# Attention score pairs issued among the last projection's row products, and the conditioning matrix's last third cut in two

## The chip, the cores and the metric

The kernel runs on one core of a Trainium2 chip. The metric is device time in microseconds (us), median over runs. Engines are named as in the profile: PE is the matrix engine (PEld its weight loads), DVE the vector engine, ACT the scalar engine, POOL the general-purpose engine, SP the engine whose queue issues every weight transfer. Each engine works through its own list of instructions strictly in the order in which it was written, and waits on semaphores that the others raise.

## The reference, cut to what matters

One inference step of a two-layer trunk over 384 tokens (128 context tokens, 256 latent tokens), model width 1024.

```python
def layer_step(x, mod, n1, n2, ...):
    sh1, sc1, g1, sh2, sc2, g2 = jnp.split(mod, 6, axis=-1)
    o, new = mix_layer(modulate(rmsnorm(x, n1), sh1, sc1), ...)   # attention A, attention B, state space C, w_out
    x = x + g1 * o
    x = x + g2 * hier_moe(modulate(rmsnorm(x, n2), sh2, sc2), ...) # 16 experts, top 2 of the best group
    return x, new

def reference(...):
    for l in range(DEPTH):                                        # DEPTH = 2
        mod_ctx = (jax.nn.silu(c_ctx) @ w_ada[l] + b_ada[l])      # w_ada[l]: 1024 x 6144
        xp, new = layer_step(xp, mod_ctx, *lw, None)
        mod_lat = (jax.nn.silu(c) @ w_ada[l] + b_ada[l])
        xs, _ = layer_step(xs, mod_lat, *lw, cache)
```

`mod` is what the text calls the conditioning: six groups of 1024 numbers. The last of them, `g2`, multiplies the experts' sum and is needed only at a layer's very end; `sc2` scales the input of the router and the experts; `g1` and `sh2` are needed in and behind the output projection.

In `mix_layer`, every block of 128 queries has four heads in attention A (windowed, with a sink) and four in attention B; the kernel works on them in pairs, 12 pairs (`PAIRS`) to a layer. The first four pairs are the context block's (128 keys), the other eight the latent blocks' (384 keys).

## The kernel before

**Stages.** A layer runs through: norm, the input projection (convolution inputs `xbc`, then the rows of q, k, v and z in six parts, `rows p m` for part p and token tile m), the state space (`ssm_in`, `seg`, `ssm_y`, `ssm_off`) woven between the rows, the heads (12 pairs), the output projection (`wout`), the second norm with the router, the experts, and the scatter back. `layer_steps(l)` writes one list of steps for a layer. PE, ACT and DVE each walk the same list and do their own part of each step, so the place of a step in the list fixes its place on all three.

**Parts 4 and 5 of the rows** make z. `rows 5 m` is the second half of the reduction: 12 matmuls of 128x512 for each tile m, after which ACT copies z out (L1726). Behind the three of them come `ssm_y 2` and `silu_z`; ACT has to change its function table for the silu and change it back.

**Heads.** `head_steps` writes the pipeline of a pair v: `scores v` (PE products at L1211, L1217, L1225; DVE maximum at L2352; ACT exponential at L1796), `scale v` one slot later (DVE reciprocal and product, L2376, L2379), `turn v` two slots later (PE transposes at L1235, ACT copies at L1812), then `values` for two pairs at a time (PE L1250, DVE copy L2387). The results of the exponential overlay `hT`, eight pair halves at a time. `ssm_off 1` and `ssm_off 2` (PE L1191, DVE L2337 and L2343) finish the state space for the two latent tiles and stand among the first pairs, with `turn_qk 2`, the transposes of the last tile's q and k (PE L1106). `gate`, `gate_norm` (ACT L1817) and `gate_scale` (DVE L2413) follow among the later pairs. At the end `turn_mix` (PE L1260) transposes the state space's output, ACT and DVE split it into two parts (L1829, L2401), and `wout` can begin (PE L1280).

**Conditioning pieces.** `("ada", l, t, k)` is a product of the two conditioning columns (32 columns wide, 128 rows deep, chunk k) with a piece of `w_ada`: 128 rows by 2048 columns, 1 MB, for third t of the matrix. PE does it as four matmuls of 512 columns, one for each quarter of the array (L725); the profile shows each fp32 matmul as two instructions, so a piece is eight. When eight pieces of a third are summed up, ACT copies the bank to `ada_rows` (L1470), PE transposes it in four pieces (`ada_turn`, L738), and DVE adds the bias into `mods` (L1907). The pieces need nothing but their transfer, and so they are strewn over the heads as work for PE; 16 of a layer's pieces belong to thirds 1 and 2. In layer 1 four of them come before the rows. Layer 0 also does the eight pieces of layer 1's third 0 (`ahead`), behind the router.

**Banks.** PSUM has eight banks. `fill` hands banks 0 to 6 out in turn and makes PE wait until the bank's last reader is through; bank 7 is the conditioning's own.

**Weights** come through a ring of eight 1 MB slots, in the order of the list `pieces`, which is derived from the steps. From the first `late` piece on only five slots (3 to 7) are used, since the others share their memory with `splits`. A load waits on SP until the former piece of its slot is used, and the loads behind it wait with it.

**Router.** Behind the last `router` product DVE copies the logits' sums (`raw`, L2452), PE turns them (`logits`, L1327), DVE picks the groups (L2465 to L2476), PE ranks the tokens (`rank`, L1339 to L1343), DVE writes the selection matrices (L2108) and PE gathers (L894). In layer 0 two conditioning pieces stand ahead of `hrow 0 1`, two behind `rank`; in layer 1 there are none, and products without use (L746) keep PE at work.

Of the kernel before, what the change touches and what calls it, by code (L numbers as in the profile page):

```python
# [49 lines left out]
FIRST_FOLD = 3  # L50
UNREAD = (10, 4, 2, 4, 3)
# [177 lines left out]

def layer_steps(l):  # L230


    ada = [("ada", l, t, k) for t in (1, 2) for k in range(KD)]
# [20 lines left out]
    at = heads.index(("scores", 2))  # L254
    heads[at:at] = [("turn_qk", 2)]
    rest = ada[burst:8] + [("ada_turn", l, 1)] + ada[8:14]
# [9 lines left out]
    s += ada[14:15] + [("o_split",)] + ada[15:] + [("wsplit", 1), ("wout",), ("router", KD - 3)]  # L266
    s += [("norm", 1), ("router", KD - 2)] + [("hrow", m, 0) for m in range(TILES)] + [("router", KD - 1)] + ahead[:2]
    s += [("raw",), ("hrow", 0, 1), ("token",), ("hrow", 1, 1), ("logits",)] + [("hshift", m, 0) for m in range(TILES)] + [("hrow", 2, 1)]
# [11 lines left out]
    if ahead:  # L280
        at = experts.index(("gua", 0, 3))
        experts[at:at] = [("ada_turn", l + 1, 0)]
# [7 lines left out]
def build(nc, a, a_out):  # L290
# [82 lines left out]
    with ExitStack() as ctx:  # L373
# [340 lines left out]
        def _(pe):  # L714
            ident = c_("ident")

            def ada(l, t, k):
# [6 lines left out]
                for q in range(4):  # L724
                    last = pe.matmul(psum[32 * q:32 * q + 32, 7, :], silu_c[:, k, :], w[:, q * 512:(q + 1) * 512],  # L725
                                     start=first_one, stop=(k == KD - 1), skip_group_check=True,
                                     tile_position=(0, 32 * q))
                if k == KD - 1:
# [5 lines left out]
            def ada_turn(l, t):  # L734
                pe.wait_ge(*taken(("ada", l, t)))
                pe.wait_ge(*fill(("adaT", l, t), 7))
                for i in range(4):
# [88 lines left out]
            def shift(l):  # L826
# [9 lines left out]
                last.then_inc(*filled(key))  # L836

# [144 lines left out]
            for l in range(DEPTH):  # L982
                for step in STEPS[l]:
# [211 lines left out]
                    elif kind == "scores":  # L1195
# [8 lines left out]
                        for kv in range(NKV):  # L1204
                            pe.wait_ge(*fill(("scores", l, 2 * v + kv)))
# [1435 lines left out]
```

## Time and profile before

| | |
|---|---|
| median of 3 runs | 774.62 us (773.35 to 775.12) |
| the profiled execution's own time | 772.99 us |
| its span, first to last instruction | 771.1 us |
| TensorE clock granted, mean | 0.996 |
| PE busy | 745.3 us, 97% of the span |
| DVE busy | 581.1 us, 75% |
| ACT busy | 506.7 us, 66% |

The span is 1.9 us short of the execution's own time, which holds what lies before the first and behind the last instruction. Busy time of PE is taken from modelled ends of pipelined matmuls, so that a gap of a few tenths can be hidden in it; a row that merges several instructions shows the time from the first one's start to the last one's end.

### The profile page before, as it was taken

Reading aid. Unit: us, or ns where it says so; the run is one execution under the profiler, and the core shown is the slowest. Engines: PE = TensorE matmul, PEld = TensorE weight load, DVE = VectorE, ACT = ScalarE, POOL = GpSimd, SP = SyncE. Lnnn points to the kernel's source line nnn. Section 1 sums busy time; section 2 is a strip of 40 time slices with the busy share of each in tenths; the row PEclk is TensorE's granted clock in tenths of the full one; section 3 lists DMA queues with packets and bytes.
Section 4 is the critical chain, followed back from the end, with each engine's and each line's share of the span. In section 5 each row is a group of like instructions: output and inputs, shape, how many; then the busy total and the mean of one; then the engine's idle time right before and its main releaser. Section 6 shows DMA issues by size and latency. Waiting matters only on the chain.

```text
span 771.1 us, 11078 instructions
## 1 busy us (share of the span) xinstructions
PE 745.3 (97%) x4068; PEld 580.2 (75%) x4068; DVE 581.1 (75%) x964; ACT 506.7 (66%) x842; POOL 50.4 (7%) x36
## 2 busy tenths in 40 slices
PE   9999999899999999999999999988999999999994
PEld 6557877458967888888878888845798888888884
DVE  4258386987566899999878746789767799998965
ACT  3048693484457877877655778457556787777854
POOL 0001342000000000000000134200000000000000
PEclk9999999999999999999999999999999999999998
DMA  9963034977338999999854203095831289999902
GB/s 350 423 273 110 14 123 153 425 269 299 110 117 357 365 363 365 376 368 346 332 221 179 82 27 130 9 400 201 318 119 56 70 329 381 373 365 369 377 27 85
DMA packets 34062, 186.22 MB, mean 241 GB/s; under 512 B 5200, under 2 KB 6608, under 8 KB 17104
## 3 DMA queue, kind: packets, MB, share of 16 engines
q1 hardware_dynamic: 34000, 185.42, 63.4%
q8 instruction: 35, 0.57, 0.3%
q14 instruction: 27, 0.22, 0.1%
HBM read 182.79 MB, written 2.62 MB: 240 GB/s over the span
## 4 chain that ended last, share of the span: by engine, by line
PE 76%; DVE 10%; ACT 7%; issue 4%; DMA 2%; SPq 1%; DVEq 0%; ACTq 0%
PE psum L916 23%; PE psum L945 12%; PE psum L1078 12%; PE psum L1280 5%; PE psum L1043 4%; PE psum L894 3%; PE psum L725 3%; PE psum L977 3%; DMA ring<-in_first 2%; DVE att L2352 1%; PE psum L1250 1%; PE psum L1148 1%; ACT split L1484 1%; PE psum L929 1%; PE psum L1162 1%
## 5 line engine op out<-in xcount | busy, mean ns | idle before, releaser
L2141 DVE TENSOR_TENSOR split<-ring,split 128x2048 fp32r<-128x2048 f32 x96 | 219.7, 2290 | 23.3 <-ACT split L1619 21.8
L1619 ACT CAST split<-ring 128x2048 fp32r<-128x2048 f32 x96 | 183.5, 1912 | 21.3 <-PE psum L945 14.7
L916 PE MATMUL psum<-split,y_hi 128*128 128x512 f32 x512 | 161.0, 395 | 0.0
L916 PEld LDWEIGHTS psum<-split,y_hi 128*128 128x128 f32 x512 | 93.6, 188 | 18.2
L916 PE MATMUL psum<-split,y_lo 128*128 128x512 f32 x256 | 100.1, 391 | 0.0
L1078 PE MATMUL psum<-ring_r,hT_hi 128*128 128x512 f32 x216 | 73.2, 393 | 0.0
L945 PE MATMUL psum<-split,hidT 128*128 128x512 f32 x256 | 69.6, 394 | 0.0
L945 PEld LDWEIGHTS psum<-split,hidT 128*128 128x128 f32 x256 | 47.3, 188 | 12.4 <-DVE hidT_lo L2146 2.7
L916 PEld LDWEIGHTS psum<-split,y_lo 128*128 128x128 f32 x256 | 48.0, 188 | 10.2
L2583 POOL TENSOR_TENSOR ud<-const,da_hi 128x1024 fp32r<-128x1024 f32 x12 | 27.3, 2293 | 390.6 <-DVE da_lo L2242 383.1
L1078 PEld LDWEIGHTS psum<-ring_r,hT_hi 128*128 128x128 f32 x216 | 40.0, 188 | 9.0 <-issue 0.8
L1796 ACT ACTIVATE hT<-psum,att 128x384 f32<-128x384 f32 (+1 forms) x48 | 24.0, 506 | 26.2 <-DVE att L2362 18.9
L725 PE MATMUL psum<-ring,silu_c 128*32 128x512 f32 x320 | 39.5, 600 | 0.4 <-DMA ring<-in_w_ada 0.4
L945 PE MATMUL psum<-split,hidT_lo 128*128 128x512 f32 x128 | 39.5, 390 | 0.0
L1526 ACT ACTIVATE row<-xT 128x384 f32<-128x384 f32 x40 | 20.4, 520 | 26.7 <-DVE xT L2052 24.4
L2052 DVE SCALAR_TENSOR_TENSOR xT<-psum,mods,xT 128x128 f32<-128x128 f32 x64 | 23.5, 412 | 17.7 <-PE psum L1280 14.3
L1043 PE MATMUL psum<-hT,ring 128*128 128x384 f32 x96 | 35.6, 503 | 0.7 <-DVE hT L2005 0.7
L1280 PE MATMUL psum<-m_hi,split 128*128 128x384 f32 x128 | 34.9, 338 | 0.0
L1280 PE MATMUL psum<-o_hi,split 128*128 128x384 f32 x128 | 34.0, 336 | 0.0
L1625 ACT CAST hidT<-psum 128x256 fp32r<-128x256 f32 x32 | 11.9, 372 | 29.0 <-PE psum L929 29.0
L1508 ACT ACTIVATE ud<-const,da_lo 128x128 fp32r<-128x128 f32 x96 | 28.7, 389 | 1.1 <-DVE da_lo L2242 1.0
L1078 PE MATMUL psum<-w_hi,hT_hi 128*128 128x512 f32 x72 | 28.2, 391 | 0.4 <-DVE dtw L2212 0.4
(326 smaller groups left out, 1444.0 us busy)
## 6 DMA issues: line engine op xcount, KB each, us to landing
ring<-in_w_gu SPq DMA_DIRECT2D x64, 1024.0 KB, 5.6
ring<-in_w_ada SPq DMA_DIRECT2D x40, 1024.0 KB, 6.9
ring<-in_w_down SPq DMA_DIRECT2D x32, 1024.0 KB, 5.6
ring<-in_w_rows SPq DMA_DIRECT2D x12, 1024.0 KB, 5.1
ring<-in_w_out SPq DMA_DIRECT2D x8, 1024.0 KB, 5.3
ring<-in_first SPq DMA_DIRECT2D x7, 1024.0 KB, 17.1
ring<-in_w_xbc SPq DMA_DIRECT2D x8, 800.0 KB, 8.2
par<-in_par SPq DMA_DIRECT2D x1, 1728.0 KB, 15.9
```

The costliest lines, as they stand in the source:

```text
L725: last = pe.matmul(psum[32 * q:32 * q + 32, 7, :], silu_c[:, k, :], w[:, q * 512:(q + 1) * 512], start=first_one, stop=(k == KD - 1), skip ...
L916: last = pe.matmul(dst, x[:, g, t, :], w[:, j, :], start=(t == 0 and i == 0), stop=(t == KD - 1 and i == 2))
L945: last = pe.matmul(psum[:, b, :], x, w[:, half * 512:(half + 1) * 512], start=(e % EPG == 0 and i == 0), stop=(e % EPG == EPG - 1 and i == ...
L1043: last = pe.matmul(bank(("xbc", l, c))[:, 0:TOK], w[:, kk, c * P:(c + 1) * P], hT[:, k, :], start=(k == 0), stop=(k == KD - 1))
L1078: last = pe.matmul(dst, x[:, k, tok], w[:, j, :], start=(k == 0 and i == 0), stop=(k == KD - 1 and i == 2))
L1280: last = pe.matmul(dst[:, 0:TOK], w[:, k, cols], x[:, k, :], start=(part == 1 and k == 0 and i == 0), stop=(part == 0 and k == 3 and i == 2))
L1508: ins = act.activation(ud[:, 1, d, h, :], c_(tri), ACT.Copy, scale=da_lo[:, m, SH * d + h:SH * d + h + 1])
L1619: act.copy(splits[unit_split(n)][:, 0, :], slot(key)).then_inc(raised("whi", l, p), 1)
L1796: act.activation(probs[:, u % 8, 0:w], src[:, 0:w], ACT.Exp, bias=att[:, 1, u:u + 1], scale=SCALE, accum_out=att[:, 2, u:u + 1]).then_inc( ...
L2052: ins = stt(xT[:, c, part], src[:, part], mods[:, l, gate + c, j:j + 1], xT[:, c, part], ALU.mult, ALU.add)
L2141: tt(lo, slot(unit_key(l, p, n)), hi.bitcast(F32), ALU.subtract).then_inc(raised("wlo", l, p), 1)
L2583: ins = tt(ud[:, 0, d, :, :], c_(tri).unsqueeze(1).to_broadcast((P, SH, P)), da_hi[:, m, 8 * d:8 * d + 8].bitcast(F32).unsqueeze(2).to_bro ...
```

## The change

- **Score pairs.** The first five head steps, `scores 0`, `scores 1`, `scale 0`, `scores 2`, `scale 1`, go between and behind the three `rows 5 m`, ahead of `ssm_y 2`. Their six banks are given by hand (`early_bank`): four that the transposes of tile 1 and the segment sums have left, then two of z's own. `ssm_off 1` and `turn_qk 2` now stand ahead of `scores 3`, `ssm_off 2` ahead of `scores 4`. One conditioning piece is left between `ssm_y 2` and the next head step in both layers (before: three in layer 0, two in layer 1).
- **Pieces.** The last third is cut in two: t = 2 is `sc2` alone, t = 3 is `g2` alone. A piece of either is 256 rows by 1024 columns, 1 MB as before; PE does it as eight matmuls of 256 columns, and there are four pieces to each. The turn of each is two transposes.
- **Places.** All of t = 2 stays ahead of `wout`, one piece in the heads and three around `o_split`. The four of t = 3 leave the heads. In layer 0 they stand inside `wout`: behind columns 6 and 7 of its third unit and columns 4 and 5 of its fourth, with the turn behind the last `router` and ahead of `hrow 0 1`; layer 1's first two `ahead` pieces move behind `hrow 1 1`. In layer 1 one stands in `wout`, two ahead of `hrow 0 1`, one ahead of `logits`, and the turn is among the experts, ahead of expert 3.
- **Slots.** `late` now begins with `scores 4` in place of `scores 0`; the loads follow the new order of steps.

```diff
+EARLY_HEADS = 5
...
+def last_piece(t):
+    return KD - 1 if t < 2 else KD // 2 - 1
+
+IN_WOUT = ({(2, KD - 2): 0, (2, KD - 1): 1, (3, 4): 2, (3, 5): 3}, {(2, KD - 2): 0})
...
-    ada = [("ada", l, t, k) for t in (1, 2) for k in range(KD)]
+    ada = [("ada", l, t, k) for t in (1, 2, 3) for k in range(last_piece(t) + 1)]
...
-    s += [("rows", 5, m) for m in range(TILES)] + [("ssm_y", 2), ("silu_z",)]
-    burst = 6 if l else 3
+    heads = head_steps()
+    early_heads, heads = heads[0:EARLY_HEADS], heads[EARLY_HEADS:]
+    s += [("rows", 5, 0)] + early_heads[0:1] + [("rows", 5, 1)] + early_heads[1:3] + [("rows", 5, 2)] + early_heads[3:]
+    s += [("ssm_y", 2), ("silu_z",)]
+    burst = early + 1
     s += ada[early:burst]
-    heads = head_steps()
-    at = heads.index(("scores", 2))
-    heads[at:at] = [("ssm_off", 1)]
     at = heads.index(("scores", 3))
+    heads[at:at] = [("ssm_off", 1), ("turn_qk", 2)]
+    at = heads.index(("scores", 4))
     heads[at:at] = [("ssm_off", 2)]
...
-    rest = ada[burst:8] + [("ada_turn", l, 1)] + ada[8:14]
+    rest = ada[burst:8] + [("ada_turn", l, 1)] + ada[8:10]
...
-    s += ada[14:15] + [("o_split",)] + ada[15:] + [("wsplit", 1), ("wout",), ("router", KD - 3)]
-    s += [("norm", 1), ("router", KD - 2)] + [("hrow", m, 0) for m in range(TILES)] + [("router", KD - 1)] + ahead[:2]
-    s += [("raw",), ("hrow", 0, 1), ("token",), ("hrow", 1, 1), ("logits",)] + ...
+    s += ada[10:11] + [("o_split",)] + ada[11:12] + [("wsplit", 1), ("wout",), ("router", KD - 3)]
+    s += [("norm", 1), ("router", KD - 2)] + [("hrow", m, 0) for m in range(TILES)] + [("router", KD - 1)]
+    s += ada[13:15] if l else [("ada_turn", l, 3)]
+    s += [("raw",), ("hrow", 0, 1), ("token",), ("hrow", 1, 1)] + (ada[15:] if l else ahead[:2])
+    s += [("logits",)] + ...
...
-    if ahead:
-        at = experts.index(("gua", 0, 3))
-        experts[at:at] = [("ada_turn", l + 1, 0)]
+    at = experts.index(("gua", 0, 3))
+    experts[at:at] = [("ada_turn", l + 1, 0) if ahead else ("ada_turn", l, 3)]
...
-            if s == ("scores", 0):
+            if s == ("scores", 4):
                 first_late = len(pieces)
...
-                pieces += [("wout", l, i) for i in (2, 3)]
+                pieces += [("wout", l, i) for i in (2, 3)] + [("ada", l, 3, k) for k in IN_WOUT[l].values()]
...
+                    for i in range(2):
+                        for q in range(4):
+                            at = D * i + 256 * q
+                            last = pe.matmul(psum[32 * q:32 * q + 32, 7, 0:256], silu_c[:, 2 * k + i, :], w[:, at:at + 256],
+                                             start=(k == 0 and i == 0), stop=(k == last_piece(t) and i == 1),
+                                             skip_group_check=True, tile_position=(0, 32 * q))
...
+            def early_bank(l, u):
+                z_banks = [uses["row", l, m, 2][0] for m in range(TILES)]
+                spare = [b % 7 for b in range(z_banks[-1] + 1, z_banks[-1] + 8) if b % 7 not in z_banks]
+                return (spare + z_banks[0:2])[u]
...
-                            pe.wait_ge(*fill(("scores", l, 2 * v + kv)))
+                            pe.wait_ge(*fill(("scores", l, 2 * v + kv), early_bank(l, 2 * v + kv) if v < 3 else None))
+                        if v == 2:
+                            turn[0] = early_bank(l, 0) - 1
...
+                                if (n, c) in IN_WOUT[l]:
+                                    ada(l, 3, IN_WOUT[l][n, c])
...
+                        src = a["w_ada"][l, 2 * k * P:(2 * k + 2) * P, (t + 2) * D:(t + 3) * D].rearrange("(i p) n -> p i n", p=P)
```

The steps from z's rows to the fourth pair in layer 0, as the lists give them (`ada t k` is a piece):

```
before: rows 5 0, rows 5 1, rows 5 2, ssm_y 2, silu_z, ada 1 0, ada 1 1, ada 1 2, scores 0, scores 1, scale 0,
        ada 1 3, ssm_off 1, turn_qk 2, scores 2, ada 1 4, scale 1, turn 0, ssm_off 2, ada 1 5, scores 3, scale 2, turn 1
after:  rows 5 0, scores 0, rows 5 1, scores 1, scale 0, rows 5 2, scores 2, scale 1, ssm_y 2, silu_z, ada 1 0, turn 0,
        ssm_off 1, turn_qk 2, scores 3, ada 1 1, scale 2, turn 1, ssm_off 2, ada 1 2, scores 4, scale 3, turn 2
```

## Rows read from the trace of the kernel before

**Rows 1.** The page's first part: busy time, share of the span, instructions.

```profile
PE 745.3 (97%) x4068; PEld 580.2 (75%) x4068; DVE 581.1 (75%) x964; ACT 506.7 (66%) x842; POOL 50.4 (7%) x36
```

**Rows 2.** Windows `ssm_y 2` to `wout`: length; busy of PE, PEld, DVE, ACT, POOL; clock; DMA.

```profile
128.67:179.03 50.36, 46.92 (x388) 25.14 (x386) 39.48 (x114) 34.17 (x99) 0.00 (x0) 1.00 0.87 336
500.16:548.55 48.39, 43.40 (x355) 24.56 (x353) 39.29 (x114) 33.87 (x99) 0.00 (x0) 1.00 0.75 283
```

**Rows 3.** Windows from DVE's `ssm_off 1` to the end of `scale 11`, both layers.

```profile
137.06:170.90 33.84, 30.40 (x247) 16.15 (x246) 30.31 (x92) 21.41 (x76) 0.00 (x0) 1.00 0.90 353
507.69:540.63 32.94, 28.01 (x224) 15.96 (x222) 30.11 (x92) 21.33 (x76) 0.00 (x0) 1.00 0.73 277
```

**Rows 4.** Timeline of DVE, layer 1's first pairs: start, duration, instruction, [idle before <-releaser].

```profile
502.16 0.69 DVE L2312 TENSOR_TENSOR y<-psum,yx 128x512 f32<-128x512 f32 x1 [4.72 <-PE psum L1162]
...
503.65 0.42 DVE L2328 TENSOR_TENSOR hin<-psum,hin 128x256 f32<-128x256 f32 x1
504.94 0.49 DVE L2352 TENSOR_REDUCE att<-psum 128x1 f32<-128x128 f32 x2 [0.87 <-PE psum L1211]
...
510.52 0.49 DVE L2352 TENSOR_REDUCE att<-psum 128x1 f32<-128x128 f32 x2
...
511.95 1.28 DVE L2337 TENSOR_TENSOR tmp<-psum,ex 128x512 f32<-128x512 f32 x2
```

**Rows 5.** Timeline of DVE, layer 0: the ends of `prep 2` and of `ssm_y 2`.

```profile
125.35 0.56 DVE L2094 TENSOR_TENSOR row<-tmp 128x384 f32<-128x384 f32 x1
130.68 0.69 DVE L2312 TENSOR_TENSOR y<-psum,yx 128x512 f32<-128x512 f32 x1 [4.77 <-PE psum L1162]
```

**Rows 6.** Timeline of ACT, layer 0: silu's two table loads, the exponential of `scores 9`.

```profile
129.56 1.28 ACT L1782 ACT_TABLE_LOAD   x1
...
132.35 1.28 ACT L1783 ACT_TABLE_LOAD   x1
...
163.66 0.56 ACT L1796 ACTIVATE hT<-psum,att 128x384 f32<-128x384 f32 x1
```

**Rows 7.** Timeline of PE: a 256-column piece of layer 0's start, 512-column pieces, one score pair.

```profile
25.91 1.07 PE L795 MATMUL psum<-ring,silu_c 128*32 128x256 f32 x16
...
131.08 2.78 PE L725 MATMUL psum<-ring,silu_c 128*32 128x512 f32 x24
...
137.31 0.49 PE L1211 MATMUL psum<-qkT 64*128 64x128 f32 x4
137.73 1.06 PE L725 MATMUL psum<-ring,silu_c 128*32 128x512 f32 x8
```

**Rows 8.** Weight loads of those 256-column pieces: duration min/median/max (ns).

```profile
L795 PEld LDWEIGHTS psum<-ring,silu_c x128: 106/109/110, 9.3 to 49.4; 128*32 128x32 f32 x128
```

**Rows 9.** Timeline of PE, layer 0: `wout`'s wait, pieces and `logits` behind the router, gather.

```profile
204.59 0.44 PE L845 MATMUL psum<-x_hi,wr_x 128*128 128x384 f32 x1 [0.80 <-DVE x_lo L2063]
...
220.75 1.92 PE L725 MATMUL psum<-ring,silu_c 128*32 128x512 f32 x16
224.44 0.74 PE L1327 MATMUL psum<-pcol,lgT 128*128 128x20 f32 x6
```

**Rows 10.** Timeline of PE, layer 1, the same place: `hrow 0 1`, `logits`, gather.

```profile
590.19 0.60 PE L1303 MATMUL psum<-const,aT 128*128 128x128 f32 x4
...
591.97 0.74 PE L1327 MATMUL psum<-pcol,lgT 128*128 128x20 f32 x6
...
597.69 3.02 PE L894 MATMUL psum<-sel,h_hi 128*128 128x512 f32 x12 [0.62 <-DVE rt L2549]
```

**Rows 11.** The page's DMA issues: count, size of one, median us to landing.

```profile
ring<-in_w_down SPq DMA_DIRECT2D x32, 1024.0 KB, 5.6
```

**Rows 12.** Timelines, layer 1: DVE's last split of `w_out`; ACT's first expert split, next squares.

```profile
568.85 2.29 DVE L2030 TENSOR_TENSOR split<-ring,split 128x2048 fp32r<-128x2048 f32 x1 [1.28 <-ACT split L1484]
...
576.93 1.91 ACT L1619 CAST split<-ring 128x2048 fp32r<-128x2048 f32 x1 [5.17 <-PE psum L1280]
580.10 0.53 ACT L1526 ACTIVATE row<-xT 128x384 f32<-128x384 f32 x1 [1.26 <-DVE xT L2052]
```

More of the change, by code:

```diff
@@ L265, in layer_steps @@
     s[at:at] = [("turn_mix",)]
-    s += ada[14:15] + [("o_split",)] + ada[15:] + [("wsplit", 1), ("wout",), ("router", KD - 3)]
-    s += [("norm", 1), ("router", KD - 2)] + [("hrow", m, 0) for m in range(TILES)] + [("router", KD - 1)] + ahead[:2]
-    s += [("raw",), ("hrow", 0, 1), ("token",), ("hrow", 1, 1), ("logits",)] + [("hshift", m, 0) for m in range(TILES)] + [("hrow", 2, 1)]
+    s += ada[10:11] + [("o_split",)] + ada[11:12] + [("wsplit", 1), ("wout",), ("router", KD - 3)]
+    s += [("norm", 1), ("router", KD - 2)] + [("hrow", m, 0) for m in range(TILES)] + [("router", KD - 1)]
+    s += ada[13:15] if l else [("ada_turn", l, 3)]
+    s += [("raw",), ("hrow", 0, 1), ("token",), ("hrow", 1, 1)] + (ada[15:] if l else ahead[:2])
+    s += [("logits",)] + [("hshift", m, 0) for m in range(TILES)] + [("hrow", 2, 1)]
     s += [("h_hi", m, 0) for m in range(TILES)] + [("shares",), ("h_lo", 0, 0), ("rank",)] + [("hshift", m, 1) for m in range(TILES)]
@@ L723, in ada @@
                     pe.wait_ge(*fill(key, 7))
[L724 to L728, printed above, removed]
+                if t < 2:
+                    for q in range(4):
+                        last = pe.matmul(psum[32 * q:32 * q + 32, 7, :], silu_c[:, k, :], w[:, q * 512:(q + 1) * 512],
+                                         start=first_one, stop=(k == KD - 1), skip_group_check=True,
+                                         tile_position=(0, 32 * q))
+                else:
+                    for i in range(2):
+                        for q in range(4):
+                            at = D * i + 256 * q
+                            last = pe.matmul(psum[32 * q:32 * q + 32, 7, 0:256], silu_c[:, 2 * k + i, :], w[:, at:at + 256],
+                                             start=(k == 0 and i == 0), stop=(k == last_piece(t) and i == 1),
+                                             skip_group_check=True, tile_position=(0, 32 * q))
+                if k == last_piece(t):
                     last.then_inc(*filled(key))
@@ L736, in ada_turn @@
                 pe.wait_ge(*fill(("adaT", l, t), 7))
-                for i in range(4):
+                for i in range(4 if t < 2 else 2):
                     last = pe.transpose(psum[:, 7, i * P:(i + 1) * P], ada_rows[:, i * P:(i + 1) * P], ident)
@@ L1383, in load @@
                     t, k = at
-                    src = a["w_ada"][l, k * P:(k + 1) * P, t * PIECE:(t + 1) * PIECE]
+                    if t < 2:
+                        src = a["w_ada"][l, k * P:(k + 1) * P, t * PIECE:(t + 1) * PIECE]
+                    else:
+                        src = a["w_ada"][l, 2 * k * P:(2 * k + 2) * P, (t + 2) * D:(t + 3) * D].rearrange("(i p) n -> p i n", p=P)
+                        dst = dst.rearrange("p (i n) -> p i n", i=2)
                 elif kind == "xbc":
@@ L1468, in ada @@
                 act.wait_ge(*full(key))
-                src = bank(key)
-                act.copy(ada_rows, src).then_inc(*was_read(key))
+                n = 512 if t < 2 else 256
+                act.copy(ada_rows[:, 0:n], bank(key)[:, 0:n]).then_inc(*was_read(key))
             def out_hi(l, n):
@@ L1662, in _ @@
                                         split_win(0, p)
-                    elif kind == "ada" and arg[2] == KD - 1:
+                    elif kind == "ada" and arg[2] == last_piece(arg[1]) or kind == "ada_turn" and arg == (0, 3):
                         ada(arg[0], arg[1])
@@ L1903, in ada @@
                 dve.wait_ge(*full(key))
-                src = bank(key).rearrange("p (i q j) -> p q i j", i=4, q=4)[:, :, :, 0:2]
-                bias = pcol[:, l * N_PROW + R_BADA + 16 * t:l * N_PROW + R_BADA + 16 * (t + 1)]
-                tt(mods[:, l, 16 * t:16 * (t + 1), :].rearrange("p (q i) j -> p q i j", q=4), src,
-                   bias.rearrange("p (q i) -> p q i", q=4).unsqueeze(3).to_broadcast((P, 4, 4, 2)), ALU.add).then_inc(*was_read(key))
+                n = 4 if t < 2 else 2
+                at = 4 * n * t if t < 2 else (t + 2) * KD
+                src = bank(key)[:, 0:n * P].rearrange("p (i q j) -> p q i j", i=n, q=4)[:, :, :, 0:2]
+                bias = pcol[:, l * N_PROW + R_BADA + at:l * N_PROW + R_BADA + at + 4 * n]
+                tt(mods[:, l, at:at + 4 * n, :].rearrange("p (q i) j -> p q i j", q=4), src,
+                   bias.rearrange("p (q i) -> p q i", q=4).unsqueeze(3).to_broadcast((P, 4, n, 2)), ALU.add).then_inc(*was_read(key))
                 dve.wait_ge(*taken(key))
-                if t != 1:
+                if t in (0, 2):
                     n = t // 2
```

2 lines of the change are left out of this document (removed).

## Prediction

> **What bounds the kernel now.** I read the page's busy times first: PE is at work for 97% of the span [rows 1], so a change that takes away no work can give back only PE's gaps, some 26 us in all. Then the windows of the stage that the change rearranges, from the last state-space product to the output projection. PE is idle there for 50.36 - 46.92 = 3.4 us in layer 0 and 48.39 - 43.40 = 5.0 us in layer 1 [rows 2]. To see who holds PE up I took the same view of the part between the first `ssm_off` on DVE and its last `scale`: DVE is busy 30.3 of 33.8 us and 30.1 of 32.9 us, and what is left is mostly the step from one dependent instruction to the next [rows 3]. The heads are a chain on DVE, and PE's pieces fill the holes under it. DVE on the other hand stands still for 4.7 us just ahead, while PE does the last rows of z [rows 4, 5], and for 0.87 us more until the first scores come [rows 4].
>
> **The change, term by term.** The sum counts from the profiled execution, 772.99 us (span 771.1 and 1.9 around it); the median of the runs shown is 774.62, 1.6 us above, and the forecast is given against that. A measurement of this kernel tells apart about 0.2%, 1.55 us.
>
> *Early pairs.* One pair takes PE 137.73 - 137.31 = 0.42 us [rows 7], three take 1.26. They are put where PE has no gap, so `ssm_y 2` starts 1.2 to 1.3 us later and the same time leaves the heads: nothing on PE's sum. What DVE does for pairs 0 to 2 (two maxima and their biases, two `scale`s) runs between the end of `prep 2`, 125.9 in layer 0, and `ssm_y 2`, 130.7 plus 1.2 [rows 5]. It is about 4.0 us, since the part of it from 504.94 to 507.69 is 2.75 with 0.3 of waiting, and the part from 510.52 to 511.95 is 1.43 [rows 3, 4]. So it fits with some 0.5 us to spare. ACT's z copies now stand between these exponentials, but PE asks for the first two z banks only behind `rows 5 2`, more than a microsecond after their copies.
>
> The function tables: the exponentials of pairs 0 to 2 come ahead of silu and run in the table that is in place; silu and its two loads still block ACT for 132.35 + 1.28 - 129.56 = 4.1 us [rows 6], now some 2 us later. Behind them stands `turn 0`'s copy, which PE's `scores 3` needs for a bank. By my count it comes free about a microsecond before DVE is done with `ssm_off 1`, so I cost this at nothing.
>
> *DVE's chain.* In layer 1 `ssm_y 2` on DVE ends at 503.65 + 0.42 + 1.2 = 505.3 [rows 4]. PE's `ssm_off 1` waits for exactly that, and DVE gets its first bank some half a microsecond on, at 505.8 in place of 507.69: 1.9 us earlier. In layer 0 the same count gives 134.3 in place of 137.06 [rows 3]: 2.8 us, since there PE did three pieces ahead of the first pair (131.08 to 133.79, 2.7 us [rows 7]). Then `scores 2` and `scale 1` no longer stand in the chain: 1.43 us in each layer. The chain's own waits I take as partly gone: layer 0 has most of them where PE was late with a piece or a turn, 0.8 us back; layer 1, 0.5. One stays, and may grow: ACT's `gate_norm` is followed by the exponential of `scores 9` (at 163.66 [rows 6]) and `scale` waits for it; in layer 0 the copy of the conditioning rows now stands there too. Together 5.0 us in layer 0 and 3.8 in layer 1, bounds 3.0 to 6.0 and 2.5 to 5.0. Behind the last `scale` the order is as it was: turns, values, three pieces, `wout`.
>
> *Can PE follow?* In layer 0 the stage holds 46.9 us of PE's work; without four pieces and the pairs it is 46.9 - 4 - 1.2 = 41.7, and the new length is 50.4 - 5.0 - 1.2 = 44.2. PE keeps 2.5 us of gaps, in layer 1 about 5. It can.
>
> *The four pieces that leave* must be paid elsewhere, each 2.78 / 3 = 0.93 us in a row and 1.07 alone [rows 7]; I take 1.0. Half-width ones cost the same: layer 0's opening already does 256-column ones, sixteen instructions in 1.07 us, as long as eight of 512 columns [rows 7]. Their transfers, 256 stretches of 4 KB, are cut as the experts' down weights are, which land in 5.6 us [rows 11].
> Layer 0: four in `wout`, +4.0; the first fills the 0.80 us for which PE waits on DVE's `x_lo` [rows 9]; two transposes fewer, -0.15: +3.05. Behind the router the new turn, +0.35 and 0.1 for ACT's copy, ahead of `logits`: +0.45. The two `ahead` pieces only change places ahead of `logits`.
> Layer 1: one in `wout` in the same gap, +0.05. Three now stand between the router and `logits`, and there is no gap to take them: `logits` starts 591.97 - 590.19 = 1.8 us behind the router and everything to the gather at 597.69 hangs on it through DVE [rows 10]. Layer 0 shows the price: with two pieces it is 224.44 - 220.75 = 3.7 us [rows 9], 1.9 more. Three cost 2.85. The gap of 0.62 ahead of the gather [rows 10] is no cover, as it lies behind DVE's chain and moves with it. The turn among the experts +0.2.
>
> *Loads.* Layer 1's first gate weights now take the last `w_out` load's slot, which comes free at 568.85 + 2.29 = 571.1. ACT wants them at 576.9, a load lands in 5.6 us [rows 11], and ACT waits for 1.26 us behind that split [rows 12]: nothing, at worst 1 us. The five loads behind it come before the experts' second unit is split. Layer 0's order keeps its distances.
>
> **Sum.** Layer 0: -5.0 + 3.05 + 0.45 = -1.5. Layer 1: -3.8 + 0.05 + 2.85 + 0.2 = -0.7. Together -2.2 us: 770.8 for the profiled execution, 772.4 against the median.
>
> **What the Trainium skill says against it.** A lone piece takes 1.07 us and one in a row 0.93 [rows 7]. The Trainium skill (TensorEngine Tiling (Array Packing), Key Properties) says that changing the tiling mode drains the engine; pieces alone between full products in `wout` pay that, and the rows agree with 0.14 us each, which my 1.0 half holds: by the rule the sum would be 0.4 us worse.
> The same page (Instruction Overhead) gives each matmul about 60 cycles: by it, as an estimate at 2.4 GHz, the eight instructions more in a half-width piece would cost 0.2 us, 3.2 us in all, and the sum would be 1.0 us slower; the piece of 1.07 us in rows 7 doesn't bear it out, and rival D works the mechanism out from rows.
>
> **Rivals.**
> A. *More gain.* Layer 1's three pieces take the place of the products without use and the short waits behind the router, and cost nothing. For: PE does nothing of use for 2 us there. Against: they stand ahead of `logits`, on the chain. It gives 2.85 more: 769.6.
> B. *No change.* What DVE wins at the start of the heads is lost again in the middle: ACT's squares and the copies behind them set the pace from `scores 9` on in both layers, so that the stage shortens by 1.2 us less in each. For: the exponential at 163.66 followed directly on the squares [rows 6]. Against: ACT is busy only 21.4 of 33.8 us there [rows 3]. -2.2 + 2.4 = +0.2: 774.8.
> C. *Slower.* `ssm_y 2` now stands behind `scale 1` in DVE's queue; that needs the exponential of pair 1, which stands on ACT behind z's copy, and `scores 2` needs PE's last row. If `scale 1` ends 0.5 us later than counted, every further microsecond moves `ssm_y 2`, PE's `ssm_off 1` and DVE's chain in both layers. From 1.1 us on, past the spare 0.5, the gain is gone; if the chain starts no earlier than before, 2.8 + 1.9 = 4.7 us are lost: 777.1. For: three engines in turn with 0.5 us to spare. Against: each of the steps is under a microsecond and DVE has 4.7 us.
> D. *Slower.* Half-width pieces cost more, since their sixteen weight loads of 109 ns [rows 8] run one behind another: 16 x 0.109 = 1.74 us in place of 1.0, for sixteen such pieces +11.8: 784. Against: the sixteen of 1.07 us in rows 7, which are the same shape.
>
> **Chances.** The forecast 0.51, A 0.13, B 0.17, C 0.15, D 0.04. The forecast's own range, by the bounds of the chain's gain and of a lone piece, is 769.8 to 775.0, so part of it lies within 0.2%. Faster by more than 0.2% (below 773.07): three quarters of the forecast and all of A, with a little of B, 0.55. Within: the rest of the forecast, most of B, 0.27. Slower: C, D, little else, 0.18. The range: 768.8 to 776.2, from A a little beyond its time to most of C.
>
> **What would show it.** The last row of z and `ssm_y 2` 1.2 us later on PE. DVE's 4.7 us of waiting ahead of `ssm_y 2` filled, and `ssm_off 1` on DVE 4.5 us behind PE's start of `ssm_y 2` (before: 8.4 and 7.5). `ssm_y 2` to `wout` 44.2 and 43.4 us long. No wait of PE at the third router product. `logits` 4.6 us behind the router in layer 1. PE's time between router and gather longer by 2.9 us there and by half a microsecond in layer 0. Wrong would be: a wait of DVE ahead of `ssm_y 2` that ends on ACT, a wait of PE at `scores 3` of more than a microsecond, a piece of 1.7 us, or a wait of ACT for the first gate weights.

## Result and the profile after

The changed kernel takes 775.0 us (median of 14 runs, 773.9 to 776.67), the kernel before 772.94 beside it: a ratio of 1.002, 95% interval 1.0012 to 1.0029. It became slower by 0.2% where 0.3% faster was forecast. The two medians lie 2.1 us apart and the ratio says 1.5: nine of the 14 times of the kernel before lie between 772.29 and 773.35 and five between 774.62 and 775.12, so that its median falls into the lower group. The profiled execution took 776.67 us with a span of 774.9.

The windows from `ssm_y 2` to `wout` in the changed kernel, and from DVE's first `ssm_off 1` to the end of the last `scale`; columns as in [rows 2]:

```profile
130.89:175.82 44.93, 42.66 (x376) 24.68 (x374) 37.07 (x102) 31.93 (x89) 0.00 (x0) 1.00 0.76 282
504.09:548.69 44.60, 38.67 (x344) 24.20 (x343) 37.07 (x102) 31.94 (x89) 0.00 (x0) 1.00 0.58 214
136.21:167.89 31.68, 29.63 (x246) 16.42 (x246) 28.74 (x84) 21.06 (x73) 0.00 (x0) 1.00 0.76 280
509.41:540.75 31.34, 25.64 (x214) 15.95 (x214) 28.74 (x84) 21.06 (x73) 0.00 (x0) 1.00 0.57 215
```

The stage did become shorter, 50.36 to 44.93 and 48.39 to 44.60 us. But part of that stands ahead of it now: `ssm_y 2` starts later. And in layer 1 PE is idle for 5.9 us of the 44.60, where it was idle for 5.0 us [rows 2]: much of the room that the four pieces left stays empty. Counted from the first product of `rows 5 0`, which no edit moves, to the first product of `wout`, the gain is 58.64 - 55.01 = 3.6 us in layer 0 and 56.67 - 54.69 = 2.0 us in layer 1 (differences of starts in the timelines).

Where the start went is seen on PE, at layer 0's first early pair:

```profile
120.81 0.71 PE L1101 MATMUL psum<-ring_r,hT_hi 128*128 128x512 f32 x2
...
123.42 0.39 PE L1101 MATMUL psum<-ring_r,hT_lo 128*128 128x512 f32 x1
123.74 0.49 PE L1236 MATMUL psum<-qkT 64*128 64x128 f32 x4
124.16 0.73 PE L1101 MATMUL psum<-ring_r,hT_hi 128*128 128x512 f32 x2
```

Row products start 0.23 us apart; this last one is followed 0.32 us later by the pair, and the next two products are recorded with 0.73 in place of 0.62. This last part is not the pair's alone: the two products behind the six 128-row transposes of `turn_qk 1` are recorded with 0.71 as well, at 120.81. From the first product of `rows 5 0` to `ssm_y 2` it was 8.28 us in both layers and is 10.08 and 10.09: 1.81 for three pairs, 0.60 each, not 0.42.

And on DVE, layer 1, the same place as [rows 4]:

```profile
500.82 0.49 DVE L2385 TENSOR_REDUCE att<-psum 128x1 f32<-128x128 f32 x2 [0.47 <-PE psum L1236]
...
504.19 0.49 DVE L2385 TENSOR_REDUCE att<-psum 128x1 f32<-128x128 f32 x2 [1.66 <-PE psum L1236]
...
506.20 0.69 DVE L2345 TENSOR_TENSOR y<-psum,yx 128x512 f32<-128x512 f32 x1 [0.49 <-PE psum L1185]
506.80 0.84 DVE L2354 TENSOR_TENSOR hin<-par,ex 64x256 f32<-64x256 f32 x2
507.68 0.42 DVE L2361 TENSOR_TENSOR hin<-psum,hin 128x256 f32<-128x256 f32 x1
509.41 1.29 DVE L2370 TENSOR_TENSOR tmp<-psum,ex 128x512 f32<-128x512 f32 x2 [1.31 <-PE psum L1214]
510.80 1.42 DVE L2376 TENSOR_TENSOR y<-y,tmp 128x512 f32<-128x512 f32 x2
```

The 4.72 us of waiting are filled down to 0.47 + 1.66 + 0.49, as forecast. But a wait of 1.31 us now stands between `hin` and `ssm_off 1`: before, pairs 0 and 1 lay ready on DVE while PE made that product, and covered it. The product's length could be read then. On PE, layer 1, in the kernel before and in the changed one:

```profile
504.97 0.70 PE L1191 MATMUL psum<-par,xbc 64*128 64x256 f32 x4
505.40 0.70 PE L1191 MATMUL psum<-hin,xbc 64*128 64x256 f32 x4
506.03 1.06 PE L725 MATMUL psum<-ring,silu_c 128*32 128x512 f32 x8
```

```profile
508.20 0.71 PE L1214 MATMUL psum<-par,xbc 64*128 64x256 f32 x4 [0.17 <-issue]
508.71 0.63 PE L1214 MATMUL psum<-hin,xbc 64*128 64x256 f32 x4
509.28 0.87 PE L1129 MATMUL psum<-const,row 128*128 128x128 f32 x6
```

It takes 1.06 us before (504.97 to 506.03) and 1.08 now. The list has a `par` and a `hin` product for the first bank and then the same for the second; the rows show the `par` products of both banks and then the `hin` products of both. The two banks fill side by side, and the first is not ready sooner. `ssm_off 1` on DVE comes 5.32 us behind the start of `ssm_y 2`, in both layers; 4.5 was forecast.

The moved pieces on PE: the four in layer 0's `wout`, then layer 1's three behind the router ([rows 9] and [rows 10] before):

```profile
200.32 1.07 PE L743 MATMUL psum<-ring,silu_c 128*32 128x256 f32 x16
...
203.97 1.07 PE L743 MATMUL psum<-ring,silu_c 128*32 128x256 f32 x16
...
207.62 1.07 PE L743 MATMUL psum<-ring,silu_c 128*32 128x256 f32 x16
...
210.91 1.07 PE L743 MATMUL psum<-ring,silu_c 128*32 128x256 f32 x16
```

```profile
590.34 1.93 PE L743 MATMUL psum<-ring,silu_c 128*32 128x256 f32 x32
592.21 0.66 PE L1330 MATMUL psum<-const,aT 128*128 128x128 f32 x4
...
594.13 1.07 PE L743 MATMUL psum<-ring,silu_c 128*32 128x256 f32 x16
595.13 0.85 PE L1354 MATMUL psum<-pcol,lgT 128*128 128x20 f32 x6
...
600.95 0.50 PE L917 MATMUL psum<-sel,h_hi 128*128 128x512 f32 x1 [0.61 <-DVE rt L2582]
```

Each half-width piece takes the 1.07 us of [rows 7]. The 0.80 us of waiting at the router product in `wout` are gone. The 0.61 ahead of the gather is still there: the three pieces are paid in full.

ACT's first expert split starts at 577.00, ended by PE and not by a load, as before [rows 12]:

```profile
577.00 1.91 ACT L1650 CAST split<-ring 128x2048 fp32r<-128x2048 f32 x1 [5.30 <-PE psum L1305]
```

One stretch of this profile does not follow from the edits alone. In layer 0, behind the router, the granted clock is 1.00 up to 228 us and then, in windows of 2 us of PE alone:

```profile
228.00:230.00 2.00, 2.00 (x12) 0.65 0.99 418
230.00:232.00 2.00, 2.00 (x12) 0.50 0.38 160
```

0.50 is the lower level, 1.2 GHz. The two `ahead` pieces there take 3.01 us in place of 1.92 [rows 9]. Of the five kernels below and here with this order of work there, two were profiled with the fall (the changed kernel and e3_l1old) and three without; of the seven with the order of before, none with it. Without it the stretch from the router to the gather takes 10.06 us, not 11.67, so it cost 1.6 us. Whether the new order makes the fall more likely is open.

### The profile page after: what moved, and what is told of

The parts are those of the page before. It is cut to its first block, busy times and chain, and to the rows that moved or that the text cites. A ratio compares the mean times of both kernels' runs of the same rounds, so it can differ in the third digit from the quotient of the medians.

```text
span 774.9 us, 11344 instructions
## 1 busy us (share of the span) xinstructions
PE 750.0 (97%) x4196; PEld 584.1 (75%) x4196; DVE 581.2 (75%) x966; ACT 507.0 (65%) x844; POOL 50.4 (7%) x36
## 4 chain that ended last, share of the span: by engine, by line
PE 80%; DVE 9%; ACT 4%; issue 3%; DMA 2%; SPq 1%; DVEq 0%; ACTq 0%
PE psum L939 23%; PE psum L1101 12%; PE psum L968 11%; PE psum L1305 9%; PE psum L1066 4%; PE psum L917 3%; PE psum L1000 3%; DMA ring<-in_first 2%; PE psum L743 2%; DVE att L2385 1%; PE psum L736 1%; DVE hT L2412 1%; PE psum L1171 1%; PE psum L1185 1%; PE psum L1275 1%
## 5 line engine op out<-in xcount | busy, mean ns | idle before, releaser
L1101 PE MATMUL psum<-ring_r,hT_lo 128*128 128x512 f32 x72 | 28.2, 391 | 0.0
```

What stands on the lines that cost most here:

```text
L1101: last = pe.matmul(dst, x[:, k, tok], w[:, j, :], start=(k == 0 and i == 0), stop=(k == KD - 1 and i == 2))
```

## Experiments

Ten kernels were run in three rounds, each beside the kernel before. A ratio is against the kernel before in the same round (medians 773.58 for e1 to e3b, 773.31 for e4 to e8, 773.47 for c3 and c4), not against the 772.94 of the first row, and like the one above it need not be the quotient of two medians. The stages are differences of starts in the timelines of one profiled execution each: **heads** from the first product of `rows 5 0` to the first of `wout`, **wout** from there to the end of the last router product, **gate** from there to the gather. An asterisk marks a stage in which the granted clock fell to 0.50 in that profile.

| kernel | median us | ratio (95%) | L0 heads | wout | gate | L1 heads | wout | gate |
|---|---|---|---|---|---|---|---|---|
| before | 772.94 | 1 | 58.64 | 41.79 | 9.65 | 56.67 | 41.81 | 7.33 |
| changed | 775.0 | 1.002 (1.0012-1.0029) | 55.01 | 45.22 | 11.67* | 54.69 | 41.72 | 10.54 |
| e1_pairs | 771.59 | 0.9963 (0.9949-0.9978) | 56.71 | 41.83 | 9.64 | 57.01* | 41.85 | 7.33 |
| e2_pieces | 779.92 | 1.0084 (1.0067-1.0101) | 57.47 | 45.24 | 10.07 | 56.89* | 41.76 | 10.55 |
| e3_l1old | 774.48 | 1.0004 (0.9992-1.0016) | 55.03 | 45.24 | 11.67* | 56.01 | 41.84 | 7.34 |
| e3b_l0old | 772.75 | 0.9986 (0.9975-0.9997) | 56.71 | 41.83 | 9.64 | 55.29* | 41.76 | 10.55 |
| e4_group | 773.88 | 1.0006 (0.9996-1.0016) | 54.59 | 45.21 | 10.06 | 54.25 | 41.77 | 10.54 |
| e5_three | 774.52 | 1.002 (1.0009-1.0031) | 55.23 | 45.21 | 10.06 | 54.27 | 41.75 | 10.55 |
| e7_three_pairs | 773.49 | 0.9999 (0.9988-1.0009) | 56.90 | 41.83 | 9.64 | 58.56* | 41.82 | 7.33 |
| e8_late_turn | 772.97 | 0.9988 (0.9978-0.9999) | 57.58 | 41.82 | 9.65 | 58.41* | 41.82 | 7.33 |
| c4_lone | 769.5 | 0.9951 (0.9937-0.9964) | 56.72 | 41.83 | 9.63 | 54.80 | 41.81 | 7.33 |
| c3_group | 768.45 | 0.9934 (0.992-0.9947) | 56.30 | 41.81 | 9.63 | 54.38 | 41.79 | 7.33 |

### Which half, which layer

Two switches by layer were put into the changed kernel: `HALVED` for the pieces (False: all full width, at the places of before) and `EARLY` for the pairs (5 head steps early as changed, 0 none).

```diff
-    ada = [("ada", l, t, k) for t in (1, 2, 3) for k in range(last_piece(t) + 1)]
+    ada = [("ada", l, t, k) for t in ((1, 2, 3) if HALVED[l] else (1, 2)) for k in range(last_piece(l, t) + 1)]
...
-    early_heads, heads = heads[0:EARLY_HEADS], heads[EARLY_HEADS:]
+    early_heads, heads = heads[0:EARLY[l]], heads[EARLY[l]:]
```

e1_pairs has `EARLY = (5, 5)` and `HALVED = (False, False)`; e2_pieces `(0, 0)` and `(True, True)`; e3_l1old `(5, 5)` and `(True, False)`; e3b_l0old `(5, 5)` and `(False, True)`.

> Early score pairs in both layers, but all sixteen conditioning pieces of the layer full width and where they were before: none in the output projection or behind the router. Theory 1 (the heads shorten by less than forecast, about 3.6 us in layer 0 and 2.0 in layer 1, and the four pieces cost their full price where they now stand, 3.4 + 0.6 and 3.1 + 0.5): the four pieces go back into the heads, 3.7 us of PE work each, where PE stands still for about 2 us in layer 0 and 5 in layer 1. So layer 0 keeps some 2.0 us of its gain, layer 1 some 1.7, and the kernel takes 769.2 us, faster than both. Theory 2 (the loss is TensorE's lower granted clock behind layer 0's router, everything else as forecast): that stretch is as before, full clock, 1.7 us better than the changed kernel, and no more: 773.3. Theory 3 (half-width pieces and their cut loads cost it): none are left, 773 or below, but no shorter wout stage than the number of pieces gives.

> The other half alone: expert gate's conditioning pieces halved in width and moved as in the changed kernel, but no score pair ahead of the last state-space product. Theory 1: the heads are a chain on DVE, so that taking four pieces out of them frees at most 1 us in layer 1 and 1.5 in layer 0, while wout and the router stage pay 3.4 + 0.6 and 3.1 + 0.5: about 5 us slower than before, 778. Theory 2: the clock falls here too, since the stretch behind the router is the same: 1.7 us, and the rest is as forecast: 774 to 775. Theory 3: slower by 3 or more too, but with pieces longer than 1.07 us or ACT waiting for loads in the trace.

> The changed kernel with layer 1's pieces as they were before (full width, all in and ahead of the heads); layer 0 as changed; pairs early in both. Theory 1: layer 1 gets back 3.1 us between router and gather and 0.5 among the experts, and loses at most 1 us in the heads, which have 5 us of holes: 2.6 us below the changed kernel, 772.4. Theory 2: the clock behind layer 0's router falls as before, so nothing is won: 775. Theory 3: the half of the loss that is layer 1's, about 1 us: 774.

> The mirror: layer 0's pieces as they were before, layer 1 as changed, pairs early in both. Theory 1: layer 0 gets back 3.4 us in wout and 0.6 behind the router (2.3 in executions in which the clock fell there), and pays about 1.6 in the heads, where PE has only 2 us of holes: 2.4 us below the changed kernel, 772.6. Theory 2: the granted clock of layer 0's stretch behind the router is back at full and with it 1.7 us: 773.3, and the clock of the whole run reads .996 in every execution.

The pairs alone make the kernel faster, by 0.37%; the pieces alone make it slower, by 0.84%. The pieces in `wout` and ahead of `logits` cost the same whatever the heads do: `wout` 45.21 to 45.24 against 41.8 in layer 0, the gate stage 10.55 against 7.33 in layer 1. What taking them out of the heads gives, with the pairs early, is 56.71 - 55.01 = 1.7 us in layer 0, against 3.4 + 0.4, and in layer 1, from the two profiles without a fall there, 56.01 (e3_l1old) - 54.69 (changed) = 1.3 us against 3.2. Without the pairs it is 1.2 us in layer 0 and nothing in layer 1 (e2_pieces against before; e2_pieces has a fall there, and such falls cost 0.6 us in e3b_l0old and 1.0 in e1_pairs). This is theory 1. Theory 2 falls as the main cause: e1_pairs and e3b_l0old have full clock behind layer 0's router, but the two differ by the pieces of layer 1 alone and by 0.23% in the ratio; and e5_three, below, takes 774.52 us with a profile at full clock all through the layers. Theory 3 falls with the 1.07 us.

Three of the four sizes missed. e3b_l0old was expected 2.4 us below the changed kernel and is 2.6 by the ratios; e3_l1old was expected 2.6 below and is 1.2, where the intervals leave about 1 us either way. e1_pairs was expected at 769.2 and took 771.59, e2_pieces at 778 and took 779.92. For e1_pairs and e3_l1old the reason stands in layer 1's heads with the old pieces: they were to lose at most 1 us of the gain, and lose 1.3 in e3_l1old and 2.3 in e1_pairs, where they take 57.01 us, longer than before. PE and ACT of e1_pairs there:

```profile
512.99 0.29 PE L1265 MATMUL psum<-mask_b,ident_b 128*128 128x128 bf16 x2
515.78 0.63 PE L771 MATMUL psum<-const,ada_rows 128*128 128x128 f32 x4 [2.50 <-ACT ada_rows L1516]
```

```profile
513.49 0.58 ACT L1842 ACTIVATE hT<-psum,att 128x384 f32<-128x384 f32 x1 [3.63 <-DVE att L2408]
...
514.72 0.43 ACT L1858 COPY pT<-psum 128x128 f32<-128x128 f32 x2
515.02 0.61 ACT L1516 COPY ada_rows<-psum 128x512 f32<-128x512 f32 x1
```

PE stands still for 2.50 us at the transposes of the conditioning rows. ACT's copy of these rows stands behind the exponential of pair 4, and that waits 3.63 us for DVE. So a generated order, `rest` spread evenly over the heads, put a copy that was ready behind a step that wasn't. Then the clock fell in this profile:

```profile
516.00:518.00 2.00, 2.00 (x14) 0.88 (x16) 1.26 (x6) 1.65 (x7) 0.00 (x0) 0.61 0.38 152
518.00:520.00 2.00, 2.00 (x12) 0.45 (x6) 0.87 (x2) 0.00 (x0) 0.00 (x0) 0.54 0.00 0
```

e3_l1old has the same 2.50 us and no fall at this place: its layer 1 heads are 1.0 us shorter. But the fall doesn't need that stand. e3b_l0old has the changed kernel's order of work in this layer; the longest wait of PE ahead in these heads is 1.34 us, and the clock falls at the same place:

```profile
514.44 0.44 PE L1275 MATMUL psum<-const,hT 128*128 128x128 f32 x2 [1.34 <-DVE hT L2427]
```

```profile
516.00:518.00 2.00, 2.00 (x10) 0.48 (x4) 1.87 (x8) 1.66 (x8) 0.00 (x0) 0.50 0.67 272
518.00:520.00 2.00, 2.00 (x14) 1.46 (x12) 1.16 (x3) 0.48 (x1) 0.00 (x0) 0.65 0.69 193
```

The changed kernel has the same 1.34 us and no fall there; e2_pieces has 1.60 us and a fall. The Trainium skill (TensorE: Matmul & The Clock Gate, Part 1) says that the chip sets this clock by how busy the engine has lately been, and, of a kernel's start, that the number of products at the lower level differs between executions of the same kernel. The falls behind waits of PE agree with the first; that the same order of work in this layer shows the fall in one profile and not in another is in keeping with the second.

### What an early pair costs, and the 1.31 us

e4_group:

```diff
-    s += [("rows", 5, 0)] + early_heads[0:1] + [("rows", 5, 1)] + early_heads[1:3] + [("rows", 5, 2)] + early_heads[3:]
+    s += [("rows", 5, 0)] + early_heads[0:3] + [("rows", 5, 1)] + [("rows", 5, 2)] + early_heads[3:]
```

> The changed kernel with its first two early pairs back to back behind the first row's products of z, in place of one behind each row. Theory 1 says that an early pair costs TensorE some 0.6 us in place of 0.42 because it changes from products over 128 rows to products over 64 rows and back, each time with a pause: one lone pair less, so the start of the last state-space product comes 0.15 to 0.2 us earlier in each layer, about 0.4 us in all and not to be told apart in the time. If the 0.6 us is not the change of form but the pair itself (its wait for a bank or for its operands), nothing moves.

Eight pair products in a row on PE in this kernel, where four took 0.49:

```profile
122.61 0.39 PE L1116 MATMUL psum<-ring_r,hT_lo 128*128 128x512 f32 x1
122.93 0.71 PE L1251 MATMUL psum<-qkT 64*128 64x128 f32 x8
123.58 0.73 PE L1116 MATMUL psum<-ring_r,hT_hi 128*128 128x512 f32 x2
```

`rows 5 0` to `ssm_y 2` is 9.67 us and not 10.09, in both layers: 0.42 less for one change of form saved, twice what was expected. The heads are shorter by 0.42 and 0.44. A second pair behind a first costs 0.23 us (122.93 + 0.65 in place of 0.42), a lone one 0.65 (two of them in e5_three, below: 9.58 - 8.28 = 1.30). So the pause is the larger part of a lone pair's price. That it comes from the change of form, and not from any small group among the row products, fits but is not shown apart. The ratio is 0.0014 below the changed kernel's, 1.1 us with overlapping intervals, of which 0.86 is this.

e5_three:

```diff
-EARLY = (5, 5)
+EARLY = (3, 3)
...
-                            pe.wait_ge(*fill(("scores", l, 2 * v + kv), early_bank(l, 2 * v + kv) if v < 3 else None))
+                            pe.wait_ge(*fill(("scores", l, 2 * v + kv), early_bank(l, 2 * v + kv) if v < (EARLY[l] + 1) // 2 else None))
...
```

`scores 2` and `scale 1` now stand behind `ssm_y 2`, ahead of `ssm_off 1`.

> The changed kernel with only two early pairs: pair 2 and the scaling of pair 1 stand behind the last state-space product, where DVE waited 1.31 us for the first bank of the state's contribution. All pieces as changed. Theory 1 (the 1.31 us is TensorE's time for the four interleaved products, and any DVE work that lies ready would fill it): DVE's wait ahead of the state's contribution goes down to 0.3 or less, the last state-space product starts 0.6 us earlier, and each layer gains 0.6 to 1.2 us: 773.2 against some 775 for the changed kernel. Rival (the heads are set by TensorE or by ACT's exponentials, not by DVE's chain): the wait goes but comes back as waits for the later pairs, and the time stays at 775.

DVE of this kernel, layer 1:

```profile
505.15 0.42 DVE L2376 TENSOR_TENSOR hin<-psum,hin 128x256 f32<-128x256 f32 x1
505.59 0.49 DVE L2400 TENSOR_REDUCE att<-psum 128x1 f32<-128x128 f32 x2
...
506.62 0.48 DVE L2427 TENSOR_SCALAR hT<-hT,att 128x128 f32<-128x128 f32 x2
507.09 1.29 DVE L2385 TENSOR_TENSOR tmp<-psum,ex 128x512 f32<-128x512 f32 x2
```

The wait of 1.31 is gone, filled by `scores 2` and `scale 1`, and `ssm_off 1` comes 5.43 us behind `ssm_y 2` in place of 5.32. So the wait is the time that PE needs for the product, and anything ready fills it. The gain is what PE's start gives, 0.5 us, and of that layer 1 keeps 0.42 and layer 0 nothing (55.23 against 55.01): there DVE waits at the second state contribution, behind PE. 0.6 to 1.2 us a layer had been expected; the time is that of the changed kernel, as the rival had it, whose later waits are seen in layer 0 alone.

### A version that beats both

e7_three_pairs has both, `EARLY = (3, 3)` and `HALVED = (False, False)`; e8_late_turn adds:

```diff
-    rest = ada[burst:8] + [("ada_turn", l, 1)] + ada[8:last]
+    rest = ada[burst:8] + [None, ("ada_turn", l, 1), None] + ada[8:last]
...
-        s += rest[done:want]
+        s += [x for x in rest[done:want] if x]
```

> Two early pairs, and all pieces full width at their old places in both layers. Theory 1: against three early pairs with the old pieces (771.6) it gains what two early pairs gain with the moved ones, 0.6 to 1.2 us a layer, as far as TensorE has holes left: 770.4, 0.4% below the kernel before. Rival: with the four pieces back in the heads TensorE has no holes left in layer 0, so that nothing more is gained there: 771.2.

> As the one with two early pairs and the old pieces, but with one step of the heads between the eighth conditioning piece and its transposes, and one between these and the next piece; the eight pieces come a little sooner for it. In layer 1 with the old pieces TensorE stood still for 2.50 us ahead of these transposes, until ACT had copied the rows behind an exponential, and 0.47 us behind them. If that hole is on the chain, about 1.5 us less than without the delay in layer 1: 769. If it is a hole that only takes the place of another one (DVE sets the pace), the time is the same, 770.4.

Both missed. In e7_three_pairs PE's stand at layer 1's transposes grew from 2.50 to 4.10 us, as the step of the heads that it falls on moved; the granted clock is 0.50 from 514 to 520 us in this profile, and the heads take 58.56 us. In e8_late_turn layer 1's stand at the transposes is gone, but PE stands 2.40 us behind `scale 3` instead, and its clock fell behind that in this profile. The mean clock is low in all their runs, .990 to .993 and .988 to .994. Spreading the pieces by count is a lottery: what matters is which step of ACT and DVE a piece falls on. So for the last two the places in layer 1 were written out:

```diff
+    after_step = {("scores", 3): ada[5:6], ("ssm_off", 2): ada[6:8], ("turn", 2): [("ada_turn", l, 1)], ("scores", 5): ada[8:9],
+                  ("scale", 5): ada[9:10], ("values", 1): ada[10:11], ("scale", 8): ada[11:12], ("gate_scale",): ada[12:13],
+                  ("wsplit", 0): ada[13:14]} if l else {}
     for i, h in enumerate(heads):
         s.append(h)
+        if l:
+            s += after_step.get(h, [])
+            continue
```

with three early pairs and old pieces; c3_group has the pairs as e4_group, c4_lone as the changed kernel, so that it differs from e1_pairs in these places alone.

> Three early pairs, the first two back to back, all pieces full width and out of wout and the router stage as in the kernel before; in layer 1 the last two pieces ahead of the conditioning transposes stand right behind the last state contribution, ahead of score pair 4, so that ACT copies the rows before it waits for that pair's exponential, and the transposes stand ahead of pair 5. Theory 1 with what the runs so far add (with the old pieces in layer 1 TensorE stood still for 2.50 us ahead of these transposes, DVE lost 1.75 us behind it, and the granted clock fell right after): the wait goes, DVE's wait for pair 6 goes with it, no fall of the clock there; layer 1 gains 1.3 us (2.3 in executions in which the clock fell) and the grouping 0.4: 769.6 us, 0.5% below the kernel before and the fastest of all. Rival (the stall only moves to the next dependent step, scale 3 and the turn behind it): 771.2, as with the pairs alone.

> The same with one early pair behind each row of z, as in the changed kernel. Theory 1: 0.4 us above the grouped one, 770.0, since an early pair alone between full products costs 0.6 and one next to another 0.4. Rival (the grouping also brings DVE's chain forward, by more than TensorE's time for the pause): 1 us above, 770.6.

ACT's copy and PE's transposes in c3_group, layer 1:

```profile
510.25 0.59 ACT L1522 COPY ada_rows<-psum 128x512 f32<-128x512 f32 x1 [0.97 <-PE psum L757]
512.91 0.58 ACT L1848 ACTIVATE hT<-psum,att 128x384 f32<-128x384 f32 x1 [2.07 <-DVE att L2414]
```

```profile
511.32 0.60 PE L777 MATMUL psum<-const,ada_rows 128*128 128x128 f32 x4
...
513.72 1.06 PE L757 MATMUL psum<-ring,silu_c 128*32 128x512 f32 x8 [0.73 <-DVE mods L1961]
```

The copy is ahead of the exponential, the transposes wait for nothing, and 0.73 us of waiting are left where 2.50 were. Layer 1's heads take 54.38 us with all the old pieces in them; e4_group, with the same pairs and four pieces fewer, takes 54.25. So with their places chosen the four pieces cost layer 1's heads 0.1 us; as the formula spreads them it is the 1.3 of e3_l1old; and outside the heads they cost 3.2. Whether chosen places would shorten the heads of e4_group too was not run. c3_group takes 768.45 us (769.6 expected), 0.66% below the kernel before. The grouping is worth 1.05 us of it, where theory 1 had 0.4 and the rival 1. By the heads it is 0.84, all of it PE's start (0.42 a layer): from `ssm_off 1` on DVE to `wout` both kernels take 41.3 us in layer 0 and 39.39 in layer 1, so the rival's mechanism isn't seen.

## Why the prediction was wrong

**The term that failed: "Together 5.0 us in layer 0 and 3.8 in layer 1".** Measured: 3.6 and 2.0. Of the two parts, the chain from `ssm_off 1` on DVE to `wout` shortened about as forecast: 41.97 to 39.61 in layer 0, 2.4 us (forecast 1.43 + 0.8), and 40.86 to 39.28 in layer 1, 1.6 (1.43 + 0.5). The start failed: `ssm_off 1` on DVE came 1.3 us earlier against `rows 5 0` and not 2.8 in layer 0, and 0.4 and not 1.9 in layer 1. The 1.5 us in each layer are two steps:
- *"One pair takes PE 137.73 - 137.31 = 0.42 us"* was read from start to start [rows 7], without the pause ahead of the pair and the one in the work behind it. Three cost 1.81 and not 1.26. The prediction gave the Trainium skill's rule on a change of tiling mode (TensorEngine Tiling (Array Packing), Key Properties) to lone pieces only; e4_group is in keeping with it at the pairs, 0.42 us for one pair of changes saved.
- *"DVE gets its first bank some half a microsecond on"*: 1.31 us, the whole product, since both banks fill side by side. The kernel before had no such wait to read, since two pairs lay over it, but the product's 1.06 us stood in its timeline; that the cover goes with the pairs was not followed. e5_three shows it.

**The pieces** were sized well: layer 0's `wout` +3.4 (forecast 3.05), layer 1's gate stage +3.2 (2.85), layer 0's +0.4 (0.45). What was not asked is what they cost where they were. The forecast let them leave for their price and took the heads' gain as one sum; in layer 1 that is 1.3 us as they were spread (e3_l1old and the changed kernel) and 0.1 with chosen places (c3_group and e4_group), in layer 0 1.7 (e1_pairs and the changed kernel). A row that hinted at it had been read: 5.0 us of idle PE in layer 1's stage [rows 2].

**The sum.** Layer 0: -3.6 + 3.4 + 0.4 = +0.2; layer 1: -2.0 - 0.1 + 3.2 = +1.1. That is +1.3 at full clock. The runs bear it out: of those with a mean granted clock of .995 or more, the changed kernel's take 774.4 us in mean (7 runs) and those of the kernel before, beside the experiments, 773.2 (41 runs), +1.2. The kernels without a fall in their layers agree as well: by their stages e4_group +0.5, e5_three +1.2, c4_lone -3.8, c3_group -4.7; by such runs +0.5, +1.2, -3.6, -4.7. What the medians show beyond it is lower clock and the two groups of the kernel before; how much is each was not separated. In the profiled execution come 1.6 us of lower clock, 0.4 ahead of the first row of z and some 0.5 behind layer 1's gather (0.2 forecast, for the turn among the experts), together the 3.8 by which the spans differ.

**Rivals.** A's mechanism is refuted by layer 1's gate stage, 7.33 to 10.54 us, with the 0.61 us ahead of the gather still there. B gave the time best, 774.8, but that is luck: what was lost was lost at the start of the heads and not in the middle, where the longest wait of DVE for ACT up to the last `scale` is 0.71 us and 1.2 in each layer was the rival's price. C is not seen: DVE was done with `scale 1` 0.49 us ahead of `ssm_y 2`, the spare 0.5 forecast. D falls with 1.07. No load was late.

**Smaller slips.** The bounds of the chain's gain, added up, reach 772.4 + 2.0 + 1.3 = 775.7 and not 775.0. By the estimate of 0.2 us a piece, the seven or eight pieces outside the heads would make the sum 1.4 to 1.6 us slower and not 1.0. And DVE's idle time in the heads is not mostly the step between dependent instructions: of 3.5 us in layer 0 [rows 3], waits listed in DVE's timeline make 2.1, of 2.8 in layer 1 they make 1.4.

## What to carry to other kernels

Before work is moved out of a stage, price it where it stands: if its engine has idle time there, removing it buys less than its length, while the new place charges in full. When work is taken from behind a product, look for the wait that it covered: the old trace doesn't show it as a wait, but shows how long the product takes. Where small steps are spread by a formula, check what each falls behind in every engine's queue: with the pieces placed so that one copy stands ahead of a waiting exponential, a layer's heads went from 57.01 to 54.80 us, some 1.0 of it the clock.

## What was not expected of the hardware

A lone group of 64-row products among 128-row products costs 0.60 to 0.65 us where its instructions take 0.42, and a second group right behind it 0.23. The granted clock fell to 0.50 once within the layers in some profiles and not in others of the same order of work (228 to 232 us in the changed kernel and e3_l1old, not in e4_group; 516 to 520 in e1_pairs, not in e3_l1old; 516 to 520 in e3b_l0old, not in the changed kernel); behind 2.50 us of standing still in e1_pairs, 1.34 in e3b_l0old, and behind a stretch whose longest wait was 0.42 us in the changed kernel. The placing of the work has a part in it: with the stands of 4.10 and 2.40 us in e7_three_pairs and e8_late_turn no run has a mean clock above .994, and c3_group, whose waits of PE there are under 1 us, has .995 to .997 in all five. What decides a single execution is open.
